# First four projections on x times the norm's weights, with the norm's factor put onto their sums

## The diff under test

The first four units ("raw") no longer multiply the normed x but `h0`, x times the norm's weights by channel, split as each quarter of x lands (`h0_split`); since the norm's factor is one number for each token, it is put onto the units' sums afterwards, when VectorE takes them out of PSUM (`raw_scale`; before, ScalarE copied them out). The sum of squares (`h_sum`), its product with ones (`h_ms`), root and reciprocal (`h_std`) come behind that, beside tile 1, and the normed x for the later units (`h_apply`) beside tiles 2 to 5. Tile 0 is loaded and split in two halves; x's quarters are interleaved with the first weight tiles, and the vectors and constants come behind tile 2, but for the norm's weights, which come first on ScalarE's queue. The first three tiles' low parts move from GpSimd to VectorE. x moves to another place in memory, so that `h0` and x live beside the rest.

```diff
@@ -227,8 +227,9 @@
         wide_cols = lambda c: slice(c * WIDE, (c + 1) * WIDE)
 
 
-        x_sb = at("x", RC, [P, KD, T])
-        x_squares = at("x_squares", RA, [P, KD, T])
+        x_sb = at("x", RX, [P, KD, T])
+        x_squares = at("x_squares", RD, [P, KD, T])
+        h0 = Split("x_gain", RB, RB + 16, KD, lambda k: ("h0_lo", k + 1))
         sq = [at("sq", 184 + 2 * i, [P, 2, T]) for i in range(2)]
         sumsq, rstd = at("sumsq", 188, [P, T]), at("rstd", 189, [P, T])
         h = Split("h", RA, RA + 16, KD, lambda k: ("h_lo", k // 2 + 1))
@@ -326,7 +327,7 @@
         w1 = [A["cmp_w1_" + s].rearrange("l d f -> (l d) f") for s in "kv"]
         for s, col in enumerate((C_KC, C_VC)):
             for u in range(2):
-                unit("raw", 2 * s + u, w_in, rows, col + u * UNIT, h)
+                unit("raw", 2 * s + u, w_in, rows, col + u * UNIT, h0)
         for i in range(4):
             unit("rope", i, w_in, rows, (C_KS, C_KW)[i // 2] + i % 2 * UNIT, h)
         unit("cmp", 0, w1[0], (0, CMP_BLOCK * HEAD_DIM), 0, kbs[0], "blocks")
@@ -388,13 +389,19 @@
 
 
 
-        before = [("h_ms", 0), ("h_std", 0), ("split", 0), ("h_apply", 0), ("split", 1), ("h_apply", 1), ("split", 2),
-                  ("h_apply", 2), ("h_apply", 3)]
+        before = [("h0_split", 0), ("split_half", 0), ("split_half", 1), ("h0_split", 1), ("h0_split", 2), ("split", 1), ("h0_split", 3),
+                  ("h_sum", 0), ("split", 2)]
         beside = [[] for _ in range(N_TILES)]
 
         def place(tile, name, i):
             beside[tile].append((name, i))
 
+        place(1, "h_ms", 0)
+        place(1, "h_std", 0)
+        for u in range(4):
+            place(LAST["raw", u], "raw_scale", u)
+        for q in range(4):
+            place(2 + q, "h_apply", q)
         for s, t in enumerate((LAST["raw", 1], LAST["cmp", 0])):
             place(t, "kb_add", s)
             for i in range(4):
@@ -492,7 +499,7 @@
 
 
         def lo_ready(t):
-            return ("w_lo_first", t + 1) if t < SLOTS else ("w_lo", t - SLOTS + 1)
+            return "w_lo", t + 2
 
         def tile_done(name, i):
             return LAST[name, i] + 1
@@ -559,14 +566,23 @@
 
         @block.sync
         def _(e):
-            for j in range(4):
+            def load_quarter(j):
                 e.dma_start(x_sb[:, 4 * j:4 * j + 4, :], xT[:, 4 * j:4 * j + 4, :]).then_inc(S[f"d_xin{j}"], 16)
-            e.dma_start(vecs, A["vecs"]).then_inc(S["d_vec"], 16)
-            for t in range(N_TILES):
+
+            load_quarter(0)
+            half = TILE_K // 2
+            e.dma_start(parts_of(0)[0][:, 0:half, :], tiles[0][0][:, 0:half, :]).then_inc(S["d_half"], 16)
+            e.dma_start(parts_of(0)[0][:, half:, :], tiles[0][0][:, half:, :]).then_inc(S["d_raw0"], 16)
+            load_quarter(1)
+            load_quarter(2)
+            for t in range(1, N_TILES):
                 if t >= SLOTS:
                     e.wait_ge(S[lo_ready(t - SLOTS)[0]], lo_ready(t - SLOTS)[1])
                 e.dma_start(parts_of(t)[0], tiles[t][0]).then_inc(S[f"d_raw{t % SLOTS}"], 16)
                 if t == 1:
+                    load_quarter(3)
+                if t == 2:
+                    e.dma_start(vecs[:, KD:], A["vecs"][:, KD:]).then_inc(S["d_vec"], 16)
                     e.dma_start(consts[:, EARLY:], A["consts"][:, EARLY:]).then_inc(S["d_const"], 16)
             for o in range(2):
                 for sig, a, b in (("fn_out_dve", D // 2, D), ("fn_out_act", 0, D // 2)):
@@ -597,7 +614,8 @@
                 bank = main[use % 3]
                 src, hi, lo = parts_of(t)
                 nk = src.shape[1]
-                e.wait_ge(S[lo_ready(t)[0]], lo_ready(t)[1])
+                if t:
+                    e.wait_ge(S[lo_ready(t)[0]], lo_ready(t)[1])
                 if name == "cmp" and i == 0 and a == 0:
                     e.wait_ge(S["kb_pad"], 2)
                 if a == 0 and use >= 3:
@@ -612,6 +630,8 @@
                 for o in range(1 if form in ("blocks", "narrow") else 2):
                     for kk in range(nk):
                         k = a + kk
+                        if t == 0 and o == 0 and kk % half == 0:
+                            e.wait_ge(S["w_lo"], kk // half + 1)
                         first = a == 0 and o == 0 and kk == 0
                         chunk_there(mv, k)
                         if form == "channel":
@@ -905,13 +925,16 @@
                     e.wait_ge(S["tile"], t - SLOTS + 1)
                 e.activation(hi, src, ACT.Copy).then_inc(S["w_hi"], 1)
 
+            def split_half(i):
+                src, hi, _ = parts_of(0)
+                v = slice(i * TILE_K // 2, (i + 1) * TILE_K // 2)
+                e.wait_ge(S[("d_half", "d_raw0")[i]], 16)
+                e.activation(hi[:, v, :], src[:, v, :], ACT.Copy).then_inc(S["w_hi"], 1)
+
             def preload_sqrt(_):
                 e.activation(stats[:, 120:121], eps, ACT.Sqrt)
 
 
-
-            def raw_out(i, z):
-                e.activation(pair(raw_c[i // 2], i % 2), z, ACT.Copy).then_inc(S["raw"], 1)
 
             def rope_out(i, z):
                 sw = evac_tmp[i % 2]
@@ -1051,14 +1074,20 @@
                                      scale=vec("ffn_w", (k0 + i) * FFN_TAPS + 2))
                 m.then_inc(S["ff_id"], 1)
 
-            evac = {"raw": raw_out, "rope": rope_out, "v_tok": v_out, "cmp": cmp_out, "gates": gates_out, "gpool": gpool_out,
+            evac = {"rope": rope_out, "v_tok": v_out, "cmp": cmp_out, "gates": gates_out, "gpool": gpool_out,
...
 
 
 
-            def h_ms(_):
+            def h0_split(q):
+                e.wait_ge(S["d_vec0"], 16)
+                e.wait_ge(S[f"d_xin{q}"], 16)
+                for k in range(4 * q, 4 * q + 4):
+                    e.activation(h0.hi[:, k, :], x_sb[:, k, :], ACT.Copy, scale=vec("norm_w", k)).then_inc(S["h0_hi"], 1)
+
+            def h_sum(_):
                 for j in range(0, 8, 2):
                     e.wait_ge(S[f"d_xin{j // 2}"], 16)
                     e.activation(pair(x_squares, j), pair(x_sb, j), ACT.Square).then_inc(S["h_sq"], 1)
@@ -1372,14 +1401,15 @@
                      "hm_score": hm_exp, "hm_flip": hm_pt, "hm_val": hm_out, "load_x2": load_x2, "hn_split": hn_hi,
                      "ff_taps": ff_taps, "ff_tanh": ff_tanh,
                      "ff_split": gated_hi, "fn_square": fn_square}
+            e.dma_start(vecs[:, 0:KD], A["vecs"][:, 0:KD]).then_inc(S["d_vec0"], 16)
             e.dma_start(consts[:, 0:EARLY], A["consts"][:, 0:EARLY]).then_inc(S["d_const0"], 16)
+            for name, i in before:
+                if name in steps:
+                    steps[name](i)
             for s in range(2):
                 e.dma_start(w2_sb[s], A["cmp_w2_" + "kv"[s]].rearrange("(k p) n -> p k n", p=P)).then_inc(S["d_w2" + "kv"[s]], 16)
             e.wait_ge(S["d_const0"], 16)
             preload_sqrt(0)
-            for name, i in before:
-                if name in steps:
-                    steps[name](i)
             e.wait_ge(S["d_vec"], 16)
             for t in range(N_TILES):
                 if SLOTS <= t + LOOK < N_TILES:
@@ -1401,10 +1431,14 @@
 
             def split(t):
                 src, hi, lo = parts_of(t)
-                if t < SLOTS:
-                    return
-                e.wait_ge(S["w_hi"], t + 1)
+                e.wait_ge(S["w_hi"], t + 2)
                 e.tensor_tensor(lo, src, hi.bitcast(F32), ALU.subtract).then_inc(S["w_lo"], 1)
+
+            def split_half(i):
+                src, hi, lo = parts_of(0)
+                v = slice(i * TILE_K // 2, (i + 1) * TILE_K // 2)
+                e.wait_ge(S["w_hi"], i + 1)
+                e.tensor_tensor(lo[:, v, :], src[:, v, :], hi[:, v, :].bitcast(F32), ALU.subtract).then_inc(S["w_lo"], 1)
 
             def lo_part(of, j, src, hi_sig, lo_sig, count):
                 e.wait_ge(S[hi_sig], count)
@@ -1611,7 +1645,21 @@
 
 
 
-            def h_ms(_):
+            def h0_split(q):
+                for k in range(4 * q, 4 * q + 4):
+                    e.wait_ge(S["h0_hi"], k + 1)
+                    e.scalar_tensor_tensor(h0.lo[:, k, :], x_sb[:, k, :], vec("norm_w", k), h0.hi[:, k, :].bitcast(F32), ALU.mult,
+                                           ALU.subtract).then_inc(S["h0_lo"], 1)
+
+            def raw_scale(u):
+                bank, full = bank_of("raw", u)
+                e.wait_ge(S["tile"], full)
+                if u == 0:
+                    e.wait_ge(S["rstd"], 1)
+                e.tensor_tensor(pair(raw_c[u // 2], u % 2), halves(bank), rstd.unsqueeze(1).broadcast_to([P, 2, T]),
+                                ALU.mult).then_inc(S["raw"], 1)
+
+            def h_sum(_):
                 n = 0
                 for j in range(8):
                     a, b = x_squares[:, 2 * j, :], x_squares[:, 2 * j + 1, :]
@@ -1632,9 +1680,6 @@
             def h_apply(q):
                 if q == 0:
                     e.wait_ge(S["rstd"], 1)
```

(24 more changed lines are left out.)

## The program it belongs to

```python
def rmsnorm(x, w):
    xf = x.astype(jnp.float32)
    y = xf * lax.rsqrt(jnp.mean(xf * xf, axis=-1, keepdims=True) + EPS)
    return (y * w.astype(jnp.float32)).astype(x.dtype)
...
        h = rmsnorm(x, norm_w[layer])
        proj = h @ w_in[layer]
        (u_pool, g_pool, q, kc_raw, vc_raw, k_sel, v_sel, k_win, v_win,
         g_nsa, g_br) = jnp.split(proj, split_at, axis=-1)
...
        kc = rope(compress(heads(kc_raw, N_KV_HEADS), cmp_pe_k[layer], cmp_w1_k[layer],
                           cmp_w2_k[layer]), cmp_pos)
        vc = compress(heads(vc_raw, N_KV_HEADS), cmp_pe_v[layer], cmp_w1_v[layer], cmp_w2_v[layer])
```

## Baseline

| | before |
|---|---|
| time, median of 3 runs | 2621.32 us (2619.78 to 2622.56) |
| profiled execution, its own time | 2616.95 us |
| its span, first to last instruction | 2615.1 us |
| TensorE matmuls (PE) busy | 2578.4 us, 99% of the span |
| VectorE (DVE) busy | 1613.6 us, 62% |
| ScalarE (ACT) busy | 1199.4 us, 46% |
| GpSimd (POOL) busy | 206.8 us, 8% |
| chain of waits that ended last, share of PE | 97% |
| mean granted TensorE clock | 0.995 |

### Profiler output for the unedited kernel

The page is one execution under the profiler, slowest core; times in us unless marked ns, Lnnn a source line. Parts: engine busy times, 40 slices in busy tenths (PEclk is TensorE's granted clock), DMA queues, the critical chain, the costliest instruction groups (busy, mean ns, idle before and its releaser), DMA issues.

```text
span 2615.1 us, 34888 instructions
## 1 busy us (share of the span) xinstructions
PE 2578.4 (99%) x14868; PEld 2257.8 (86%) x14868; DVE 1613.6 (62%) x1747; ACT 1199.4 (46%) x1364; POOL 206.8 (8%) x222
## 2 busy tenths in 40 slices
PE   6999999999999999999999999999999999999998
PEld 5989998888998889999777988888888888888887
DVE  6555666555555675699765455555577764577754
ACT  3444445444343456444554344434455543455543
POOL 3600011110000020000000000000011100011100
PEclk8999999999999999999999999999999999999999
DMA  6566545554455756555555546656555555555554
GB/s 213 181 211 204 167 137 188 172 197 164 149 176 177 261 189 216 181 190 192 181 174 179 193 157 207 205 199 223 190 190 187 192 193 192 194 185 185 180 190 145
DMA packets 352890, 490.69 MB, mean 188 GB/s; under 512 B 8416, under 2 KB 227168, under 8 KB 352224
## 3 DMA queue, kind: packets, MB, share of 16 engines
q1 hardware_dynamic: 340976, 463.96, 53.6%
q10 hardware_dynamic: 10736, 21.37, 2.5%
q0 software_dynamic: 1024, 3.15, 0.4%
HBM read 484.25 MB, written 4.19 MB: 187 GB/s over the span
## 4 chain that ended last, share of the span: by engine, by line
PE 97%; DVE 2%; ACT 1%; DMA 0%; issue 0%; SPq 0%; DVEq 0%; ACTq 0%
PE bank L590 24%; PE bank L592 24%; PE bank L591 24%; PE bank L653 13%; PE bank L654 6%; DVE sq L1643 1%; PE bank L756 1%; PE bank L743 0%; PE bank L815 0%; PE bank L838 0%; DMA x<-x 0%; PE bank L707 0%; PE bank L741 0%; PE bank L874 0%; PE bank L850 0%; PE bank L742 0%
## 5 line engine op out<-in xcount | busy, mean ns | idle before, releaser
L1407 DVE TENSOR_TENSOR w_lo<-w_raw,w_hi 128x2048 fp32r<-128x2048 f32 (+1 forms) x442 | 998.8, 2261 | 734.2 <-ACT w_hi L906 734.0
L906 ACT ACTIVATE w_hi<-w_raw 128x2048 fp32r<-128x2048 f32 (+2 forms) x445 | 837.5, 1884 | 686.7 <-PE bank L592 555.4
L653 PE MATMUL bank<-hn,w_hi 128*128 128x512 f32 x1408 | 493.6, 396 | 0.1
L654 PE MATMUL bank<-hn,w_lo 128*128 128x256 f32 x1408 | 392.8, 279 | 0.0
L653 PEld LDWEIGHTS bank<-hn,w_hi 128*128 128x128 f32 x1408 | 264.3, 188 | 64.2 <-DVE hn L1878 0.4
L590 PE MATMUL bank<-h_hi,w_hi 128*128 128x256 f32 x1040 | 297.9, 286 | 15.1 <-DVE h_lo L1411 15.1
L592 PE MATMUL bank<-h_hi,w_lo 128*128 128x256 f32 x1040 | 295.5, 284 | 0.0
L591 PE MATMUL bank<-h_lo,w_hi 128*128 128x256 f32 x1040 | 295.5, 284 | 0.0
L654 PEld LDWEIGHTS bank<-hn,w_lo 128*128 128x128 f32 x1408 | 265.1, 188 | 0.1
L590 PEld LDWEIGHTS bank<-h_hi,w_hi 128*128 128x128 f32 x1040 | 200.8, 193 | 17.1 <-issue 9.6
L591 PEld LDWEIGHTS bank<-h_lo,w_hi 128*128 128x128 f32 x1040 | 200.9, 193 | 0.0
(11 more groups left out here) (362 smaller groups left out, 4474.2 us busy)
## 6 DMA issues: line engine op xcount, KB each, us to landing
w_raw<-w_in SPq DMA_DIRECT2D x168, 1024.0 KB, 5.1
w_raw<-w_up SPq DMA_DIRECT2D x88, 1024.0 KB, 5.1
w_raw<-w_down SPq DMA_DIRECT2D x40, 1024.0 KB, 5.0
w_raw<-w_merge SPq DMA_DIRECT2D x32, 1024.0 KB, 5.5
w_raw<-w_nsa_out SPq DMA_DIRECT2D x16, 1024.0 KB, 5.0
w_raw<-w_out SPq DMA_DIRECT2D x16, 1024.0 KB, 5.1
w_raw<-w_mem_kv SPq DMA_DIRECT2D x16, 1024.0 KB, 5.4
w_raw<-w_o SPq DMA_DIRECT2D x16, 1024.0 KB, 5.1
```

What stands on the lines that cost most here:

```text
L653: e.matmul(bank[:, :], hi[:, kk, cols], mv.both[:, a + kk, :], start=a + kk == 0, stop=True, skip_group_check=True)
L654: m = e.matmul(bank[:, T:], lo[:, kk, cols], mv.hi[:, a + kk, :], start=False, stop=True, skip_group_check=True)
L906: e.activation(hi, src, ACT.Copy).then_inc(S["w_hi"], 1)
L1407: e.tensor_tensor(lo, src, hi.bitcast(F32), ALU.subtract).then_inc(S["w_lo"], 1)
```

## Timing with the edit

Faster: a run takes 0.54% less time than it did.

The changed kernel takes 2605.45 us (median of 4 runs, 2604.70 to 2609.38), the kernel before beside it 2620.55 us (4 runs). The ratio is 0.9946 with a 95% interval of 0.9931 to 0.9960: 0.54% faster, 15.1 us by the medians, 10 to 18 us by the interval. The forecast was 2606.3 us.

The account below looks back on a forecast made before the run. TensorE was taken to bound the kernel from about 30 us on. Its gap-free start moving from 33.8 to 18.3 us saves 15.5 us, less 0.5 us for a lower clock, giving 2606.3 us, range 2602.5 to 2612 us.

Parts of the forecast that it names:

- TensorE bounds the kernel behind 30 us: From about 30 us to the end TensorE is full, so what is saved before that should reach the end whole.
- the head: TensorE's lost time at the start: its gap-free start moves from 33.8 to 18.3 us, saving 15.5 us.
- TensorE is held at tile 2 by VectorE's order: At tile 2, TensorE waits for VectorE's products, squares, sums, then the split of tile 2, ending at 29.6 us.
- VectorE has some slack behind that: Behind tile 2, GpSimd's 32 additions, from near 42 us, may stretch the last products, where some slack is left.
- 0.5 us taken off for a lower clock: After TensorE's wait at tile 2, a lower clock was expected to cost 0.5 us of the 15.5 us saving.
- The strongest way to the other side: Products wait for all 32 GpSimd additions; TensorE loses up to 24 us behind tile 6, near 2630 us; slower given 0.02.

## Review

### Why the prediction was right, and where its sum was not

The main cause: TensorE no longer waits for the normed x. In the first 110 us of the kernel before it waited 15.1 us for the low parts of the normed x, and 7.4 us for the squares (total, times, longest):

```profile
PE bank L590 <- DVE h_lo L1411: 15.1, 5, 9.0
PE bank L664 <- DVE x_squares L1625: 7.4, 3, 6.7
```

In the changed kernel it waits for neither, only for weights: 10.3 us for tile 0, 0.3 us for tile 1, 2.2 us for tile 8. Its first weight tile starts at 10.3 us instead of 22.8 us, and its work from tile 2 on stands as if it had run without a gap from 16.7 us (tile 2 at 28.05 us, less 96 matmuls of 0.118 us) instead of 33.8 us. That is 17 us; the new wait of 2.2 us before tile 8, with a lower clock behind it, gives 4.0 us back, and 12.9 us are left at 175 us and still near 1,860 us. The medians differ by 15.1 us, with an interval of 10 to 18 us.

How the parts share it, by the start of one later event (the sums of the "gates" unit, 187.7 us before, 174.8 us changed):

| kernel | event, us |
|---|---|
| before | 187.72 |
| before, first three low parts on VectorE | 188.36 |
| all of the change but the order of the transfers | 178.77 |
| changed | 174.79 |
| changed, first three low parts on GpSimd again | 177.69 |
| changed, two quarters of normed x made later | 171.11 |

Between the second and the third row stand the products with x before its norm, the loading of tile 0 in halves and the early load of the norm's weights: 9.6 us together, which no run takes apart. An estimate gives the halves about 3.4 us of it: with the old order of transfers the second half of tile 0 had landed by 14.2 us; high and low part of a whole tile (1.91 and 2.29 us) behind that would end at 18.4 us, where TensorE began at 15.06 us. The order of the transfers adds 4.0 us. Taking GpSimd out of VectorE's way brings nothing alone (0.6 us the other way), and 2.9 us once the norm is off the path: before, VectorE's time beside GpSimd was exchanged for subtractions and waits of its own, and the 2 us by which the normed x still came sooner met a lower granted clock of TensorE (0.69 instead of 0.78 from 22 to 50 us).

Point by point:

- That TensorE bounds the kernel behind 30 us, so that what is saved at the head reaches the end: right. The lead of 12.9 us at 175 us is 12.9 us near 1,860 us.
- That TensorE is held at tile 2 by VectorE's order (last products, squares and sums, then the low part of tile 2), until 29.6 us: 1.6 us too late, and only half right. VectorE's work came in the order told, a little sooner: tile 1 was ready to split at 14.4 us, not 15.2; the four products ended at 20.2 us, not 21.2; squares and sums took 5.6 us, not 6.1, since their records overlap; the low part of tile 2 was ready at 28.0 us. But TensorE did not wait for it. The sum leaves out that the norm's product with ones now lies between tiles 1 and 2, 16 matmuls that keep TensorE 3.5 us, where before it lay in time that TensorE lacked operands anyway. TensorE's own work from tile 1 on (18.67 us) and VectorE's work ended within 0.1 us of each other, which is luck. By this trace, less work on VectorE alone would have brought nothing there; no run tried it.
- That VectorE has some slack behind that, with 0.5 us taken off for a lower clock: this is the term that failed. From 37 to 63 us the chain of waits of the changed kernel runs through ScalarE and VectorE alone, in steps of 7.9, 7.4 and 8.4 us for a tile (from one low part to the next), where TensorE needs 48 x 0.118 = 5.7 us:

```profile
38.94 2.29 DVE w_lo L1435
...
44.93 1.91 ACT w_hi L926
...
46.87 2.29 DVE w_lo L1435
49.16 1.01 DVE sq L1688 x2
50.17 0.61 DVE h_lo L1445
...
50.81 1.00 DVE sq L1688 x2
...
52.38 1.91 ACT w_hi L926
...
54.31 2.29 DVE w_lo L1435
...
62.71 2.30 DVE w_lo L1435
```

  ScalarE's high part of the next tile stands in its queue behind the high parts of normed x; these wait for VectorE's products, which stand behind VectorE's low part of the tile, which waits 1.90 us for ScalarE. Neither engine is full (from 50 to 60 us ScalarE was busy 3.95 us, VectorE 8.03 us), but they take turns. Of the step of 7.4 us VectorE works 5.5 us and waits 1.90 us: its work alone is as long as TensorE's tile, and the wait makes it longer. These steps eat up TensorE's distance, and at tile 8 it stands:

```profile
65.06 0.38 PE L607 MATMUL bank<-h_hi,w_hi 128*128 128x256 f32 x1 [2.20 <-DVE w_lo L1435]
...
65.87 0.28 PE L607 MATMUL bank<-h_hi,w_hi 128*128 128x256 f32 x1
65.99 0.28 PE L608 MATMUL bank<-h_lo,w_hi 128*128 128x256 f32 x1
...
66.54 0.42 PE L609 MATMUL bank<-h_hi,w_lo 128*128 128x256 f32 x1
66.75 0.41 PE L607 MATMUL bank<-h_hi,w_hi 128*128 128x256 f32 x1
```

  After 2.2 us of waiting, the matmuls start 0.12 us apart and 1.4 us later 0.21 us apart: the granted clock from 60 to 70 us is 0.83. Together that is 34 matmuls fewer in 10 us (52 instead of 86), 4.0 us. With the last two quarters of normed x made beside tiles 6 and 7 instead of 4 and 5, the same work left no such wait, and the event came 3.7 us earlier.
- The strongest way to the other side, that the products wait for all 32 of GpSimd's additions, 24 us: it did not happen. The products took 0.52 us in the mean instead of 0.44 us, and the additions 0.97 us instead of 0.76 us.

So the predicted time came out in part by luck. Two terms were off in opposite directions: the head was worth 17 us and not 15.5, and 4.0 us came back where 0.5 us had been taken off. By the trace the saving is 12.9 us, 2 us below the forecast of 15. The medians' 15.1 us do not contradict this. The runs of the kernel before lie between 2616.81 and 2622.56 us, those of the changed one between 2604.70 and 2609.38 us, and the two profiled executions, 2616.95 and 2609.38 us, are near the fast end of the one and at the slow end of the other. They differ by 7.6 us, and by an estimate of 12.1 us with the 4.5 us of the up-projections put level. That the other runs differ by these 4.5 us too is likely, but not shown, as they left no trace.

### What to carry to other kernels

A factor that is constant along the contraction, such as a norm's, need not stand ahead of the first product: multiply what has landed and put the factor onto the sums; then order the transfers so that the first product's two operands land first, which here was another 4 us. When the bounding engine is let go earlier, look at the stages behind for queues in which two helper engines wait for each other's last piece: neither looks full in the profile, but the period of their turns (here 7.4 to 8.4 us) has to be below the bounding engine's (5.7 us). Count what the change puts onto the bounding engine once it is full, such as the norm's product here (3.5 us). And an interference on a helper (GpSimd beside VectorE) can be worth nothing while something else stands on the path (0.6 us the other way here), and some us once that has gone (2.9 us).

### What the runs showed of the hardware

VectorE's products of two operands in SBUF are held beside GpSimd's subtractions: twelve took 16.3 us with GpSimd on the first tiles and 4.9 us without. The Trainium skill, page "SBUF — State Buffer", section "Who interferes with whom", says that a VectorE instruction with two SBUF inputs contends with a GpSimd instruction that reads SBUF. These runs agree.

The up-projection's matmuls have two levels, 394 and 277 ns or 398 and 281 ns (medians; 512 and 256 columns), at a granted clock of 1.00 in both: in the same 180 us the kernel before ran 520 of each and the changed one 510. The rows of those with 512 columns, of the kernel before and of the changed one, between 1,900 and 2,080 us (min/median/max ns):

```profile
L653 PE MATMUL bank<-hn,w_hi x520: 392/394/395, 1899.9 to 2079.8; 128*128 128x512 f32 x174
```

```profile
L673 PE MATMUL bank<-hn,w_hi x510: 395/398/403, 1899.9 to 2079.8; 128*128 128x512 f32 x170
```

The kernel before with GpSimd's subtractions moved to VectorE ran at 398 and 281 ns too, so it takes nothing of the change to `h0` to run at that level; what sets it stays open, with one trace of each kernel.
